# Splitting the feed-forward weights in the last stage of a streaming encoder: which engine makes which half

## The edit

VectorE makes all low halves, one piece at a time. ScalarE makes the high halves one piece at a time; the high half of piece m is made at step m - 3, the low half at step m - 2. ScalarE squares the rectified up result twice, once rounded into the high part and once in full into `tmp`, and VectorE no longer squares. GpSimd has no part in the splitting.

```diff
--- before.py
+++ after.py
@@ -87,25 +87,22 @@
         assert mp.at <= self.early_at
         sem = lambda name: ctx.enter_context(nc.semaphore("r_" + name))
         self.loaded = [sem(f"loaded{i}") for i in range(self.slots)]
-        self.consts, self.whi_ready, self.wlo_dve, self.wlo_pool = (sem(z) for z in
-                                                                    ("consts", "whi_ready", "wlo_dve", "wlo_pool"))
-
-    def split_act(self, act, q):
+        self.consts, self.whi_ready, self.wlo_ready = (sem(z) for z in ("consts", "whi_ready", "wlo_ready"))
+
+    def split_act(self, act, m):
+
+        q, e = divmod(m, 2)
         z = q % self.slots
         act.wait_ge(self.loaded[z], 16 * (q // self.slots + 1))
-        self.nc.scalar.activation(self.whi[z][:, :, :, :], self.wst[z][:, :, :, :], ACT.Copy).then_inc(self.whi_ready, 1)
-
-    def split_dve(self, dve, q):
+        self.nc.scalar.activation(self.whi[z][:, e, :, :], self.wst[z][:, e, :, :], ACT.Copy).then_inc(self.whi_ready, 1)
+
+    def split_dve(self, dve, m):
+
+        q, e = divmod(m, 2)
         z = q % self.slots
-        dve.wait_ge(self.whi_ready, q + 1)
-        self.nc.vector.tensor_tensor(self.wlo[z][:, 0, :, :], self.wst[z][:, 0, :, :], self.whi[z][:, 0, :, :].bitcast(F32),
-                                     ALU.subtract).then_inc(self.wlo_dve, 1)
-
-    def split_pool(self, pool, q):
-        z = q % self.slots
-        pool.wait_ge(self.whi_ready, q + 1)
-        self.nc.gpsimd.tensor_tensor(self.wlo[z][:, 1, :, :], self.wst[z][:, 1, :, :], self.whi[z][:, 1, :, :].bitcast(F32),
-                                     ALU.subtract).then_inc(self.wlo_pool, 1)
+        dve.wait_ge(self.whi_ready, m + 1)
+        self.nc.vector.tensor_tensor(self.wlo[z][:, e, :, :], self.wst[z][:, e, :, :], self.whi[z][:, e, :, :].bitcast(F32),
+                                     ALU.subtract).then_inc(self.wlo_ready, 1)
 
 
 def project(nc, ctx, a, out, scratch, keep):
@@ -1173,8 +1170,6 @@
                     pool.wait_ge(tot_ready, i - 1)
                 kv, right = halves(k, i)[:, ..., 0:m], totals(i)[:, ..., 1:2]
                 nc.gpsimd.tensor_tensor(kv, kv, right.to_broadcast(list(kv.shape)), ALU.mult).then_inc(ks_ready, 1)
-        for i in range(ring.early):
-            ring.split_pool(pool, i)
         for t in range(3):
             r = r_of(t)
             pool.wait_ge(so_ready, t + 1)
@@ -1208,7 +1203,8 @@
                 r = P if j < NBAND else NEW
                 nc.scalar.activation(wT[j % 2][0:r, 4, :], psW[0:r, 4, :], ACT.Copy).then_inc(wT_out, 1)
             if 3 <= turn < 3 + ring.early:
-                ring.split_act(act, turn - 3)
+                ring.split_act(act, 2 * (turn - 3))
+                ring.split_act(act, 2 * (turn - 3) + 1)
             if turn == LEVELS - 1:
                 act.wait_ge(a_ready, LEVELS)
                 nc.scalar.activation(Ax[:, :, :], psA[0][:, :, :], ACT.Copy).then_inc(crossed, 1)
@@ -1329,8 +1325,8 @@
                     merge(i)
                 if i < LEVELS - 1:
                     take(i)
-        for i in range(ring.early):
-            ring.split_dve(dve, i)
+        for m in range(2 * ring.early):
+            ring.split_dve(dve, m)
         dve.wait_ge(loaded["s"], 16)
 
         def new_states(i):
@@ -1512,7 +1508,7 @@
     psN = ps_("psN", [P, FIN])
 
     consts, init, piece_done = sem("consts"), sem("init"), sem("piece_done")
-    wlo_dve, wlo_pool = ring.wlo_dve, ring.wlo_pool
+    wlo_ready = ring.wlo_ready
     tr_ready, mhi_ready, mlo_ready = sem("tr_ready"), sem("mhi_ready"), sem("mlo_ready")
     h_ready, hsq_ready, hsum_done, rms_ready, rinv_ready, nhi_ready, nlo_ready = (
         sem(z) for z in "h_ready hsq_ready hsum_done rms_ready rinv_ready nhi_ready nlo_ready".split())
@@ -1536,7 +1532,10 @@
 
 
     AHEAD = 3
-    split_at = {max(0, 2 * q - AHEAD): q for q in range(ring.early, NPAIR)}
+    high_at, low_at = {}, {}
+    for m in range(2 * ring.early, len(pieces)):
+        high_at.setdefault(max(0, m - AHEAD), []).append(m)
+        low_at.setdefault(max(0, m - AHEAD + 1), []).append(m)
     STEPS = len(pieces)
 
     def store(sp, c):
@@ -1568,9 +1567,6 @@
     @block.gpsimd
     def _(pool):
         nc.gpsimd.memset(eps[:, :], EPS).then_inc(init, 1)
-        for i in range(STEPS + 1):
-            if i in split_at:
-                ring.split_pool(pool, split_at[i])
 
     @block.scalar
     def _(act):
@@ -1595,10 +1591,14 @@
                     act.wait_ge(hsum_done, KD)
                     nc.scalar.activation(rms[:, :], psN[:, :], ACT.Sqrt, scale=1.0 / D, bias=eps[:, :]).then_inc(rms_ready, 1)
             elif kind == "u":
-                act.wait_ge(usq_ready, c + 1)
-                nc.scalar.activation(uhi[:, c, :], tmp[c % 2][:, :], ACT.Copy).then_inc(uhi_ready, 1)
-            if i in split_at:
-                ring.split_act(act, split_at[i])
+
+                act.wait_ge(relu_ready, c + 1)
+                nc.scalar.activation(uhi[:, c, :], rel[c % 2][:, :], ACT.Square).then_inc(uhi_ready, 1)
+                if c >= 2:
+                    act.wait_ge(ulo_ready, c - 1)
+                nc.scalar.activation(tmp[c % 2][:, :], rel[c % 2][:, :], ACT.Square).then_inc(usq_ready, 1)
+            for m in high_at.get(i, []):
+                ring.split_act(act, m)
 
     @block.vector
     def _(dve):
@@ -1629,14 +1629,14 @@
                     dve.wait_ge(rinv_ready, 1)
 
                 dve.wait_ge(piece_done, i)
+                if c >= 2:
+                    dve.wait_ge(usq_ready, c - 1)
                 nc.vector.scalar_tensor_tensor(out=rel[c % 2][:, :], in0=psU[res_of[piece] % NPS][:, 0:FIN], scalar=0.0,
                                                in1=rinv[:, :], op0=ALU.max, op1=ALU.mult).then_inc(relu_ready, 1)
-                dve.wait_ge(relu_ready, c + 1)
-                nc.vector.tensor_tensor(tmp[c % 2][:, :], rel[c % 2][:, :], rel[c % 2][:, :], ALU.mult
-                                        ).then_inc(usq_ready, 1)
             if i >= 2 and pieces[i - 2][0] == "u":
                 k = pieces[i - 2][1]
                 dve.wait_ge(uhi_ready, k + 1)
+                dve.wait_ge(usq_ready, k + 1)
                 nc.vector.tensor_tensor(ulo[:, k, :], tmp[k % 2][:, :], uhi[:, k, :].bitcast(F32), ALU.subtract
                                         ).then_inc(ulo_ready, 1)
             if kind == "d" and part == 3:
@@ -1645,8 +1645,8 @@
                     dve.wait_ge(stored[c % 2], 16 * (c // 2))
                 nc.vector.tensor_tensor(yb[c % 2][:, :], psU[res_of[piece] % NPS][:, 0:FIN], hid[:, c, :], ALU.add
                                         ).then_inc(y_ready, 1)
-            if i in split_at:
-                ring.split_dve(dve, split_at[i])
+            for m in low_at.get(i, []):
+                ring.split_dve(dve, m)
 
     @block.tensor
     def _(pe):
@@ -1674,7 +1674,7 @@
             z, ps = q % NR, psU[res_of[piece] % NPS]
             if kind == "o" and c >= 2:
                 sum_squares(c - 2)
-            pe.wait_ge(wlo_pool if e else wlo_dve, q + 1)
+            pe.wait_ge(wlo_ready, i + 1)
             n = res_of[piece] - NPS
             if n >= 0 and part == 0:
                 last_kind, lc, _ = results[n]
```

## What the kernel has to compute

```python
def merge_and_ffn(x, oa, ob, oc, gc, onorm_c, w_o, norm_ffn, w_up, w_down):
    ...
    h = x + jnp.einsum('bte,ed->btd', mixed, w_o)
    u = jax.nn.relu(jnp.einsum('btd,df->btf', rmsnorm(h, norm_ffn), w_up))
    return h + jnp.einsum('btf,fd->btd', u * u, w_down)
```

## Where the time went without the edit

| what | value |
|---|---|
| time, median of 3 runs | 839.54 us (838.66 to 841.4) |
| span of the profiled execution (slowest core; all cores 828.4 to 837.9) | 837.9 us |
| first and last piece of the last stage | 599.8 to 835.3 us |
| PE / DVE / ACT / POOL busy, share of the span | 93% / 51% / 39% / 35% |
| high copy of a pair, ScalarE (L96), mean of 36 | 1906 ns |
| low half of a piece on VectorE (L101), mean of 36 | 1349 ns |
| low half of a piece on GpSimd (L107), mean of 36 | 3372 ns |
| square of the up result, VectorE (L1635), mean of 32 | 1297 ns |
| rectifier (L1632), low part (L1640), VectorE, means | 419, 420 ns |
| high part of the square, ScalarE (L1599), mean | 422 ns |
| TensorE (L1695) idle until a low half on VectorE | 34.1 us, 26 times (matmuls and weight loads together) |
| TensorE (L1695) idle until the low part of the rows (L1622) | 4.3 us, 2 times (both together) |
| VectorE idle ahead of the gating at 587.66 us, in `mix` | 7.45 us |
| matmuls of TensorE in 660 to 760 us, five windows | 133, 134, 133, 141, 141 |

### Profiler output for the unedited kernel

How to read it: one execution, slowest core, us unless ns; L and a number is a source line. 1 busy time by engine, 2 the same in 40 slices (tenths; PEclk the granted TensorE clock), 3 DMA queues, 4 the chain that set the end, 5 groups by cost and what they waited for, 6 DMA issues and landing times. The chain is left out here.

```text
span 837.9 us, 13375 instructions; the slowest of 8 cores (828.4 to 837.9 us)
## 1 busy us (share of the span) xinstructions
PE 776.3 (93%) x5164; PEld 694.0 (83%) x5164; DVE 430.1 (51%) x841; ACT 326.6 (39%) x626; POOL 295.5 (35%) x257
## 2 busy tenths in 40 slices
PE   4799899998999999999999996989899888889998
PEld 2496568887898989898898986977898877889998
DVE  3356264447255655647382743561366777775220
ACT  4443533434243444434342452442443333343320
POOL 2454152335122222222222223250154444458661
PEclk9899999998999999999999996696899999999999
DMA  7674832405121102030200486000544544445560
GB/s 214 164 227 129 227 134 63 153 13 139 35 68 63 39 20 82 1 101 2 75 2 11 151 254 204 1 1 2 178 155 147 171 142 145 147 151 186 187 209 24
DMA packets 35391, 92.53 MB, mean 110 GB/s; under 512 B 4000, under 2 KB 20384, under 8 KB 30336
## 3 DMA queue, kind: packets, MB, share of 16 engines
q1 hardware_dynamic: 35328, 91.67, 35.1%
HBM read 83.65 MB, written 8.01 MB: 109 GB/s over the span
## 5 line engine op out<-in xcount | busy, mean ns | idle before, releaser
L1027 PE MATMUL p_psP<-p_whi,p_xhi 128*128 128x512 f32 (+1 forms) x376 | 155.2, 413 | 19.5 <-DVE p_wlo L687 8.0
L107 POOL TENSOR_TENSOR r_wlo<-r_wst,r_whi 128x1024 fp32r<-128x1024 f32 x36 | 121.2, 3372 | 113.3 <-ACT r_whi L96 113.3
L1027 PE MATMUL p_psP<-p_whi,p_xlo 128*128 128x512 f32 (+1 forms) x376 | 150.8, 401 | 0.0
L1027 PE MATMUL p_psP<-p_wlo,p_xhi 128*128 128x512 f32 (+1 forms) x376 | 150.6, 401 | 0.0
L1027 PEld LDWEIGHTS p_psP<-p_whi,p_xhi 128*128 128x128 f32 (+1 forms) x376 | 69.4, 185 | 41.0 <-issue 10.3
L1695 PE MATMUL f_psU<-f_nhi,r_whi 128*128 128x260 f32 x256 | 74.5, 291 | 15.4 <-DVE r_wlo L101 13.4
L1027 PEld LDWEIGHTS p_psP<-p_whi,p_xlo 128*128 128x128 f32 (+1 forms) x376 | 68.8, 183 | 20.6 <-issue 0.8
L96 ACT ACTIVATE r_whi<-r_wst 128x2048 fp32r<-128x2048 f32 x36 | 68.4, 1906 | 42.3 <-DMA r_wst<-in_w_ff 42.3
L101 DVE TENSOR_TENSOR r_wlo<-r_wst,r_whi 128x1024 fp32r<-128x1024 f32 x36 | 48.5, 1349 | 69.8 <-ACT r_whi L96 69.8
L1027 PEld LDWEIGHTS p_psP<-p_wlo,p_xhi 128*128 128x128 f32 (+1 forms) x376 | 69.5, 185 | 17.8 <-issue 0.5
L1024 PE MATMUL p_psP<-p_xhi,p_whi 128*128 128x256 f32 (+1 forms) x288 | 84.2, 292 | 0.0
(11 more groups left out here) (235 smaller groups left out, 1730.9 us busy)
## 6 DMA issues: line engine op xcount, KB each, us to landing
r_wst<-in_w_ff SPq DMA_DIRECT2D x36, 1024.0 KB, 4.9
p_wst<-in_w_in SPq DMA_DIRECT2D x32, 512.0 KB, 8.7
p_nat<-in_np SPq DMA_DIRECT2D x14, 512.0 KB, 4.3
p_xst<-in_xp SPq DMA_DIRECT2D x14, 512.0 KB, 6.7
e_bias<-in_bias SPq DMA_DIRECT2D x2, 1280.0 KB, 13.1
scratch_b<-p_ob SPq DMA_DIRECT2D x6, 256.0 KB, 2.0
e_kvB<-scratch_b SPq DMA_DIRECT2D x1, 1536.0 KB, 9.0
p_xst<-in_x SPq DMA_DIRECT2D x2, 576.0 KB, 8.6
```

What stands on the lines that cost most here:

```text
L107: self.nc.gpsimd.tensor_tensor(self.wlo[z][:, 1, :, :], self.wst[z][:, 1, :, :], self.whi[z][:, 1, :, :].bitcast(F32), ALU.subtract).then_ ...
L1027: last = nc.tensor.matmul(ps[0:r, :], xa[b % 2][:, kk, t * P:t * P + r], wa[z][:, kk, :], **args)
```

## Expected

The prediction took a loop of 7.19 us a pair, against TensorE's 5.76, to bound the up product; 18.8 us there plus 3 us at the turn make 21.8 us, so 839.5 becomes about 818 us, range 814 to 824.

## Measured

The kernel now needs 3.2% less time.

The kernel after takes 814.28 us in the median of four executions, 812.09 to 814.36 us in three of them. The ratio to the kernel before is 0.9683, with a 95% interval of 0.9654 to 0.9712: 26.6 us of 839.54 us less (24.2 to 29.0), which is about 813 us. The profiled execution's own time is 812.09 us; the span of its slowest core is 810.3 us, against 837.9 us before.

The account below looks back on a forecast made before the run.

Parts of the forecast that it names:

- The way to a slower kernel: Last three products: a piece's steps still one after another, about 4.0 us against 3.6, 852 us; chance of slower 0.03.
- The change removes GpSimd's work and breaks the loop.: Up product: the 7.19 us loop goes; VectorE 2.07 and ScalarE 1.85 us a piece stay under TensorE's 2.88.
- nothing ahead of the last stage would move: Ahead of the last three products: two extra low halves, 2.5 us of VectorE, fall into its 7.45 us of idle time.
- the turn from the output product to the up product: Between these products TensorE idled 4.3 us, the normalized rows' low part taking 1.59 us; about 3 us come back.
- the stalled stretch: Up product, 660 to 760 us: 677 matmuls, 81.2 us of work, so about 18.8 us come back.

## Afterwards

### Why the time came out 4 to 5 us under the prediction

**The main cause** of the 26.6 us was foreseen as a mechanism. In the up product VectorE, ScalarE and GpSimd ran in a loop of 7.19 us a pair of weight pieces (high copy 1.8 us, low half 1.23, a square held by GpSimd 2.16, a few operations of 0.35 to 0.44 us up to the next pair's square and its high part, behind which the next high copy stood), while TensorE needs 5.76. With half-size high copies made one step ahead of their low halves, the loop no longer bounds: with that part alone, GpSimd still splitting and the square still on VectorE, the kernel took 815.3 us (ratio 0.9712), and the up product went from 114.2 to 92.6 us, the same as with the whole change. The other parts are not needed there. Putting the square back on VectorE left 0.9672, putting GpSimd back left 0.9712, and the up product stayed at 92.5 to 92.6 us in both. The way to a slower kernel that the prediction named, all steps of a piece one after the other in about 4 us, did not come about: from the second up piece to the end TensorE took 2.87 us a piece.

**"The change removes GpSimd's work and breaks the loop."** Right in its outcome, loose as to the cause. Taking GpSimd out alone gave 824.9 us, since a loop of 6.60 us stayed; moving the square alone gave 830.2 us, since the hold moved to the next operation with two SBUF inputs. What takes the loop out of TensorE's way is the step order together with the half-size copies: making the low half a step later, with full copies, still left a loop of 6.05 us and 822.0 us. Once it is out of the way, a hold of 1.3 to 2.0 us a pair costs TensorE nothing.

**The step that failed: that nothing ahead of the last stage would move.** The prediction summed the last stage only and said of the stage before it, `mix`, that two more low halves on VectorE fit its idle time. They do. But it left out that GpSimd's two early low halves, which the change takes away, held a VectorE scaling on TensorE's path: 1.83 us against 0.50, and TensorE's wait 3.5 us against 2.1. The scaling took 1.83 or 1.84 us on every core of the five kernels that keep these halves, and 0.50 on every core of the three without them. From the last prompt score product to the last stage the mean core takes 48.1, 47.7, 49.0 and 48.7 us in the four trials that keep GpSimd's early halves, and 48.8 before; without them it takes 46.4 after and 46.5 in both trials. The means of the two groups, 48.5 and 46.5, are 2.0 us apart. Taking GpSimd alone out of the kernel before is one of these trials, and in `mix` it changes nothing but who makes the early halves; it gave 46.5 us, with a wait of 2.1 us. Of the 2.0 us 1.4 are the shorter wait. The rest goes with the granted clock behind it, which stood at 0.50 (1.2 GHz) from 564.3 to 581.4 us before, 17.1 us, and from 563.6 to 577.3 us after, 13.7 us. Why that time was shorter is not shown; single cores with GpSimd's early halves took 44.3 to 50.1 us for the stretch, by the length of their time at half clock.

**A term mis-sized: the turn from the output product to the up product, "about 3 us" of 4.3 us of idle time.** The 4.3 us add the wait of TensorE's matmuls, 2.0 us, to that of its weight loads, 2.2 us, and both are the same wait. Against that the prediction left the clock out. The first 20 us of the up product on the slowest core before, on core 5 before, and on the slowest core after (windows view of L1695: us, busy and count, granted clock, DMA):

```profile
626.80:646.80 20.00, 17.37 (x130) 0.91 0.43 149
624.00:644.00 20.00, 17.44 (x144) 1.00 0.47 158
622.50:642.50 20.00, 19.48 (x163) 1.00 0.51 165
```

TensorE ran 130 matmuls of the product before and 163 after: 33 x 0.120 = 4.0 us. The windows of before, one us each, show the wait and the clock:

```profile
630.00:631.00 1.00, 0.00 (x0) 1.00 0.97 410
631.00:632.00 1.00, 0.47 (x4) 1.00 0.14 57
632.00:633.00 1.00, 1.00 (x7) 0.80 0.00 0
633.00:634.00 1.00, 1.00 (x6) 0.50 0.00 0
634.00:635.00 1.00, 1.00 (x6) 0.50 0.00 0
635.00:636.00 1.00, 1.00 (x7) 0.50 0.00 0
636.00:637.00 1.00, 1.00 (x10) 0.99 0.00 0
```

After 2.0 us without a matmul the granted clock fell from 1.00 to 0.50 (2.4 to 1.2 GHz) for some 3.4 us (0.4 us of 632 to 633, and 633 to 636). At half speed that is 1.7 us more, which with the 2.0 us of idle time makes 3.7 of the 4.0. The clock fell so on seven of the eight cores. On core 5 the wait was 2.0 us too, the granted clock stayed at 1.00, and TensorE ran 144 matmuls: 14 x 0.120 = 1.7 us for the clock again. After, the low part of the rows takes 0.49 us instead of 1.59, TensorE does not wait for it, and the granted clock stays at 1.00 at this turn on all eight cores. Yet core 5's up product took 113.8 us before, against 114.2 in the mean: most of what TensorE does not lose at the turn it loses later in the loop.

**The term for the stalled stretch, 18.8 us, was about 1 us short.** The prediction took TensorE's lost time from 660 to 760 us out of counts of matmuls in five windows, 682 in all, less 5 for those counted twice. One window over the whole stretch gives 674, and 839 after:

```profile
660.00:760.00 100.00, 83.87 (x674) 81.02 (x673) 73.13 (x93) 38.15 (x42) 51.68 (x16) 1.00 0.43 148
660.00:760.00 100.00, 100.00 (x839) 100.00 (x838) 56.68 (x79) 49.71 (x77) 0.00 (x0) 1.00 0.58 191
```

165 x 0.120 = 19.8 us. The same is left of the stage's 24.5 us after the turn (4.0) and the rest of the output product (0.7).

**Sum.** 19.8 + 4.0 + 0.7 + 2.0 = 26.5 us, against 21.8 predicted and 26.6 (24.2 to 29.0) measured. The miss is 2.0 us of `mix`, 1.0 us each of the turn and the stalled stretch, and 0.7 us of the output product, which the prediction left out. All four lie on the same side.

### What to carry to other kernels

When three engines make operands for TensorE, write down the loop that closes between them and its period: every term counts in it until its period drops under TensorE's, and then none does. Try first to let each consumer use what was made one step earlier, in smaller pieces: here that alone gave the whole gain of the stage, where moving one piece of work between engines gave at most half. When work is taken off GpSimd, look at every place where it ran, as an operation of VectorE beside it may have been held on the path there too.

### What the runs showed of the hardware that was not expected

VectorE's scaling of 128x544 float32 elements in SBUF has a single SBUF tensor (and one column of factors) as input, and I had not expected it to be held; it took 1.83 us beside GpSimd's subtraction and 0.50 us without, on every core of every trace. The Trainium skill, page "SBUF — State Buffer", section "SBUF: two separate sides", names operations in a 2-port performance mode beside those with two SBUF inputs as ones that take the shared pair; that the scaling ran in such a mode no run here shows. The rectifier, which reads PSUM and SBUF, was not held: 0.41 to 0.43 us in all 32 of its runs before.

A wait of 2.0 us on TensorE was followed by some 3.4 us at half the clock on seven of the eight cores, and by none on the eighth.
